# Stand-in products taken out of TensorE's queue in a two-layer decoder trunk

## Chip, cores and metric

The kernel runs on one core of a Trainium2 chip (trn2), in one launch, with all weights in float32 in HBM. The metric is device time in microseconds (us). A measurement is the median of several runs, and one more execution is recorded by the hardware profiler. TensorE's clock has two levels here, 1.2 and 2.4 GHz; the profile gives the granted clock of a stretch as a share of the higher one.

## What is computed

Two layers over 256 positions of width 1024. Both are conditioned on one vector c: each layer has six modulation vectors (shift, scale and gate for the mixer and for the channel part), which come out of a 1024 x 6144 matrix. Layer 0 is stick-breaking attention and a dense SwiGLU of width 2816; layer 1 is latent attention and a top-2-of-8 expert SwiGLU of width 1408.

```python
cond = jax.nn.silu(c)
for layer in range(DEPTH):
    mod = (cond @ ada_w[layer] + ada_b[layer])[:, None, :]
    sh_m, sc_m, g_m, sh_f, sc_f, g_f = jnp.split(mod, 6, axis=-1)
    h = _rmsnorm(x, gn[0]) * (1.0 + sc_m) + sh_m
    ...
    x = x + g_m * _rmsnorm(y, gn[1])
    h = _rmsnorm(x, gn[2]) * (1.0 + sc_f) + sh_f
    if layer % 2 == 0:
        y = _swiglu(h, ffn_w_gu[f], ffn_w_down[f])
    else:
        y = _moe(h, moe_w_router[f], moe_b_router[f], moe_w_gu[f], moe_w_down[f])
    x = x + g_f * _rmsnorm(y, gn[3])
```

The router takes the two best of eight experts for a position, and softmax over their logits gives their weights.

## The kernel before

Five engines each have a program written out by hand; semaphores tie them together, and nothing reorders an engine's instructions. SyncE streams the weights in pieces of 1 MB (128 x 2048 float32) through a ring of six slots; a piece is requested when the slot is counted free (`freed`). ScalarE makes the upper part of a weight piece (`w_hi`, line 557; `m_hi`, line 895), VectorE the lower part (`w_lo`, lines 1049 and 1508), and VectorE's subtraction frees the slot. A product is then three products on TensorE: upper by upper, upper by lower, lower by upper (lines 1687 to 1689, 1722 to 1725, and in the expert stage 2176 to 2197). A float32 product of another kind stands in the profile as two records.

The modulation vectors are not computed on TensorE. VectorE multiplies each ada_w piece by cond and sums it into `acc` (lines 1068, 1084, 1090); TensorE only sums `acc` over its 128 partitions, with products by a tile of ones: line 1813 (first modulation, with line 1807 for the last piece), `mod_columns` (line 1768) and `gate_spread` (line 1778).

A sub-layer begins in this way: VectorE and ScalarE normalise x to `xhat`; TensorE turns it, one half of the positions after the other (`transpose_xhat`, line 1758, which waits for `xhat_done`); VectorE (line 1117) and ScalarE (line 647) apply scale and shift to the turned halves; ScalarE writes the upper part `hT_hi` (line 651) and VectorE the lower part `hT_lo` (line 1122). The first product of the sub-layer waits for `hT_lo`. VectorE first shifts by `mod_mm` (lines 1230, 1145), which TensorE signals after the modulation products.

`keep_clock(n, b)` (line 1745) issues n products of the tile of ones by itself into bank b of PSUM, 128 columns each. Nothing reads them; they have no wait of their own and signal nothing. The calls stand in TensorE's program at these places:

- first modulation: 8 ahead of the transposes (line 1798), 9 ahead of the products of line 1807, which wait for the fourth ada_w piece to land, and 8 behind those of line 1813 (line 1816);
- first layer boundary (attention to SwiGLU of layer 0): 4 and 3 behind the two halves of `mod_columns`, 1 between the two halves of `transpose_xhat`, 5 behind it (lines 1921 to 1925);
- second boundary (layer 0 to layer 1): 4 behind the transposes (line 1961);
- routing: 3 ahead of and 1 behind the first `turn_rows`, which turns x for the router (lines 2113, 2115), 3 behind the router's products (line 2125), and 5 between the small products that count the positions of each expert (lines 2131 to 2134) and the gather by a selection matrix `sel` (line 2146), with which the first expert's rows are fetched (line 2136).

Around the routing VectorE computes logits, ranks and rows in a chain of small instructions (lines 1517 to 1558); `member_ok` starts the small products, `sel0_ok` (line 1551) the gather. After it the expert stage begins: eight visits of 18 weight pieces each, with `xe_hi` and `xe_lo` on the left.

Of the kernel before, what the change touches and what calls it, by code (L numbers as in the profile page):

```python
# [28 lines left out]
P = 128  # L29
# [40 lines left out]
def trunk(nc, x_d, c_d, pos_d, ada_w, ada_b, norm_g, sb_w_in, sb_w_out, mla_w_in, mla_g_q, mla_w_q_up,  # L70
# [83 lines left out]
    with ctx:  # L154
# [3 lines left out]
        def sb(name, shape, dt=F32, at=None):  # L158
            if at is None:
                at = cursor[0]  # L160
                cursor[0] += (4 * piece_elems(shape[1:]) + 31) // 32 * 32
            return nc.alloc_sbuf_tensor_at(name, shape, dt, offset=at)
# [13 lines left out]
        ones = sb("ones", [P, P])  # L176
# [127 lines left out]
        ps = ctx.enter_context(nc.psum_tensor("ps", [P, 8, 512], F32))  # L304
# [116 lines left out]
        def _(sp):  # L421
# [6 lines left out]
            for n, (_, _, src, shape) in enumerate(stream):  # L428
                if n >= R:
                    sp.wait_ge(freed, n - R + 1)  # L430
                for g in gains_at.get(weight_no.get(n), ()):
                    l, w = gates[g]
                    if l:
                        sp.wait_ge(x_done, TC * (w + 1))
                    sp.dma_start(gate[w][:, :], norm_g[l, 2 * w + 1:2 * w + 2, :].broadcast_to([P, D]))\
                        .then_inc(s_gain[w], 16)
                load(sp, n, src, shape)
# [1246 lines left out]
        def _(pe):  # L1684
# [57 lines left out]
                            ins.then_inc(half_way, 1)  # L1742
                ins.then_inc(used, 1)

            def keep_clock(n, b=7):

                for _ in range(n):
                    pe.matmul(ps[:, b, 0:P], ones[:, :], ones[:, :], start=True, stop=True)

            def transpose_xhat(v, b0=0, between=None):  # L1750
                for c in range(TC):
                    if c and between is not None:
                        keep_clock(*between)
                    pe.wait_ge(xhat_done, TC * v + c + 1)
                    for b in range(4):
                        for a in range(2):
                            k = 2 * b + a
                            ins = pe.transpose(ps[:, b0 + b, a * T + c * P:a * T + (c + 1) * P],
                                               xhat[:, c, k * P:(k + 1) * P], ident[:, :])
                        if c + 1 == TC:  # L1760
                            ins.then_inc(tr_done, 1)

            def mod_columns(v, b, parts=range(2), at=0, width=1):

                l, w = divmod(v, 2)
                for s in parts:
                    for k in range(DC):
                        ins = pe.matmul(ps[:, b, at + s * DC + k:at + s * DC + k + width],
                                        acc[:, (3 * w + s) * D + k * P:(3 * w + s) * D + (k + 1) * P],
                                        ones[:, 0:width], start=True, stop=True)  # L1770
                    ins.then_inc(mod_mm, 1)

            def gate_spread(n, b0, parts=range(2)):

                s = 3 * gates[n][1] + 2
                pe.wait_ge(bias_in, 16 * (n + 1))
                for a in parts:
                    ins = pe.matmul(ps[:, b0 + a, :], ones[:, :], acc[:, s * D + a * 512:s * D + (a + 1) * 512],
                                    start=True, stop=True)
                if a == 1:  # L1780
                    ins.then_inc(gate_mm, 1)
# [13 lines left out]
                                   ident[0:NROWS, 0:NROWS])  # L1795
            ins.then_inc(rowsT, 1)
            pe.wait_ge(freed, 1)
            keep_clock(8, 2)
            transpose_xhat(0, 4)

            keep_clock(9, 2)
            n = ada_no[0, 0, 3]
            piece = paired_piece(n, 0, 3)[0]
            wait_piece(pe, n)
# [6 lines left out]
            for s in range(2):  # L1811
                for j in range(4):
                    ins = pe.matmul(ps[:, 3 * s, j * P:(j + 1) * P], first_half[:, s, j * P:(j + 1) * P], ones[:, :],
                                    start=False, stop=j == 3, skip_group_check=True)
                ins.then_inc(mod_mm, 1)
            keep_clock(8, 2)

            def later_mod_columns():
                pe.wait_ge(x47_ok, 2)
# [98 lines left out]
            pe.wait_ge(gate_ok, 1)  # L1918
            pe.wait_ge(freed, ada_no[0, 2, 3] + 1)
            mod_columns(1, 0, (0,), width=P)  # L1920
            keep_clock(4, 1)
            mod_columns(1, 0, (1,), width=P)
            keep_clock(3, 1)
            transpose_xhat(1, 4, (1, 1))
            keep_clock(5, 1)

            M = first["gu"]
            for j in range(FG):
# [23 lines left out]
            for n in range(2):  # L1952
                for c in range(TC):
                    ins = pe.matmul(ps[:, 1, (TC * n + c) * P:(TC * n + c + 1) * P],
                                    trig[:, n, c, :, :].rearrange("p r f -> p (r f)"), ident[:, :],
                                    start=True, stop=True)
            ins.then_inc(trig_mm, 1)
            mod_columns(2, 0, (1,), width=P)
            transpose_xhat(2, 4)
            pe.wait_ge(mod_ok, mod_no[2, 1])  # L1960
            keep_clock(4, 0)
            pe.wait_ge(trigT_ok, 1)

            M = first["mla_in"]
# [34 lines left out]
            for c in range(TC):  # L1999
                for k in range(2):  # L2000
                    ins = pe.matmul(ps[:, 0, T + c:T + c + 1], sq[:, k, c * P:(c + 1) * P], ones[:, 0:1],
                                    start=k == 0, stop=k == 1)
# [9 lines left out]
            n = no_of[M + 4]  # L2012
# [85 lines left out]
            def turn_rows(c):  # L2098
                pe.wait_ge(x_done, TC * 2 + c + 1)
                for b in range(2):  # L2100
                    for a in range(4):
                        k = 4 * b + a
                        ins = pe.transpose(ps[:, 2 * c + b, a * P:(a + 1) * P], x[:, c, k * P:(k + 1) * P], ident[:, :])
                    ins.then_inc(xr_mm, 1)

            def route(c, ks):
                for k in ks:
                    ins = pe.matmul(ps[:, 0, c * LW:(c + 1) * LW].rearrange("p (r e) -> p r e", e=E), xT32[:, c, k, :],
                                    wr_mod[:, k, :].unsqueeze(1).broadcast_to([P, LW // E, E]),
                                    start=(k == 0), stop=(k == DC - 1))  # L2110
                return ins

            keep_clock(3, 5)
            turn_rows(0)
            keep_clock(1, 5)
            pe.wait_ge(mod_r, 2)
            pe.wait_ge(xr_a, 1)
            route(0, range(3))
# [3 lines left out]
            pe.wait_ge(xr_a, 2)  # L2122
            pe.wait_ge(xr_d, 2)
            route(1, range(DC)).then_inc(lg_mm, 1)
            keep_clock(3, 5)
            gate_spread(3, 4)
            pe.wait_ge(member_ok, 1)
            for c in range(TC):
# [4 lines left out]
            for c in range(TC):  # L2133
                ins = pe.matmul(ps[:, 0, 272:272 + E], ones_r[:, :], member[:, c, :], start=(c == 0), stop=(c == TC - 1))
            ins.then_inc(pos_mm, 1)
            keep_clock(5, 6)

            pe.wait_ge(xhat_done, TC * 4)
            for c in range(TC):
# [174 lines left out]
```

## Time and profile before

| | |
|---|---|
| median of 3 runs | 832.69 us (832.5 to 832.72) |
| profiled execution | 832.63 us, its span 831.1 us |
| TensorE busy (products / weight loads) | 804.7 us (97%) / 713.3 us (86%) |
| VectorE, ScalarE, GpSimd busy | 688.9 us (83%), 543.1 us (65%), 31.1 us (4%) |
| data moved by DMA | 284.31 MB, mean 342 GB/s |
| mean granted clock of TensorE | 0.997 |

A span runs from the first to the last instruction of the execution; the device time has a little around it. PE is TensorE, PEld its weight loads, DVE VectorE, ACT ScalarE, POOL GpSimd, SP SyncE. The page gives the busy time of each engine, the chain of work that ended last and the costliest groups of instructions; the trace behind it answers for any stretch. In a timeline a row is an instruction or a run of like ones: start, time from the first start to the last end, engine, line, operation, result and operands, shapes, number of records, and in brackets the idle time before it with what released it. The end of a product includes the time it takes to pass through the array, so two neighbours overlap, and spacing is read from starts. Busy TensorE time counts stand-in products like any others.

### The profile page before, as it was taken

What the parts mean: (1) busy time and instruction counts of PE and PEld (TensorE: products, weight loads), DVE (VectorE), ACT (ScalarE), POOL (GpSimd) and SP (SyncE); (2) the same over time, 40 slices, a digit from 0 to 9 for tenths busy, and PEclk for the clock granted to TensorE, in tenths of its full rate; (3) what the DMA queues carried; (4) which work ended last, traced back from release to release, by engine and by line L of the source; (5) the groups of instructions that cost most, each with busy time, mean ns of one, the idle gap of its engine ahead of it and who ended that gap; (6) DMA issues with size and microseconds to landing.
All of it is one profiled execution on the core that took longest, in us unless ns stands there. A gap on an engine that the chain in (4) does not pass through costs nothing.

```text
span 831.1 us, 12502 instructions
## 1 busy us (share of the span) xinstructions
PE 804.7 (97%) x4692; PEld 713.3 (86%) x4692; DVE 688.9 (83%) x585; ACT 543.1 (65%) x574; POOL 31.1 (4%) x48
## 2 busy tenths in 40 slices
PE   4999999999999999999999999999999999999995
PEld 4999788999999888898878888888888888888884
DVE  4998786788889875779477888888989898898998
ACT  5347846544343433766478797878878797878875
POOL 1000000000000000000002000000000000000130
PEclk9999999999999999999999999999999999999998
DMA  9999685499899997389948999999999999999992
GB/s 342 413 419 367 237 313 193 175 373 361 313 359 394 381 360 271 127 318 420 421 157 291 414 378 422 355 405 367 395 400 356 409 355 420 352 407 399 356 409 79
DMA packets 46794, 284.31 MB, mean 342 GB/s; under 512 B 6029, under 2 KB 6032, under 8 KB 21157
## 3 DMA queue, kind: packets, MB, share of 16 engines
q1 hardware_dynamic: 41002, 269.06, 83.6%
q0 software_dynamic: 3584, 12.60, 3.9%
q10 hardware_dynamic: 2170, 2.13, 0.8%
q8 instruction: 26, 0.43, 0.2%
q14 instruction: 12, 0.09, 0.0%
HBM read 258.09 MB, written 25.17 MB: 341 GB/s over the span
## 4 chain that ended last, share of the span: by engine, by line
PE 78%; DVE 7%; issue 5%; ACT 4%; DMA 4%; POOL 1%; SPq 0%; DVEq 0%; ACTq 0%; POOLq 0%
PE ps L2176 9%; PE ps L2181 9%; PE ps L2177 9%; PE ps L1722 7%; PE ps L1724 7%; PE ps L1725 7%; PE ps L2192 4%; PE ps L2197 4%; PE ps L2193 4%; PE ps L1689 4%; PE ps L1687 4%; PE ps L1688 4%; DMA ring<-in_ada_w 2%; DVE w_lo L1049 2%; DMA y_rows<-ysb 1%
## 5 line engine op out<-in xcount | busy, mean ns | idle before, releaser
L1508 DVE TENSOR_TENSOR w_lo<-ring,w_hi 128x2048 fp32r<-128x2048 f32 (+1 forms) x96 | 210.2, 2201 | 31.2 <-ACT w_hi L895 30.9
L557 ACT ACTIVATE w_hi<-ring 128x2048 fp32r<-128x2048 f32 (+1 forms) x58 | 110.2, 1900 | 152.3 <-PE ps L1725 93.7
L895 ACT ACTIVATE w_hi<-ring 128x2048 fp32r<-128x2048 f32 (+1 forms) x96 | 175.5, 1839 | 9.2 <-PE ps L2181 9.0
L1049 DVE TENSOR_TENSOR w_lo<-ring,w_hi 128x2048 fp32r<-128x2048 f32 (+1 forms) x58 | 131.8, 2272 | 46.0 <-ACT w_hi L557 45.7
L1722 PE MATMUL ps<-hT_hi,w_hi 128*128 128x256 f32 x512 | 146.0, 285 | 1.8 <-DVE hT_lo L1122 1.5
L1724 PE MATMUL ps<-hT_lo,w_hi 128*128 128x256 f32 x512 | 144.9, 283 | 0.0
L1725 PE MATMUL ps<-hT_hi,w_lo 128*128 128x256 f32 x512 | 144.9, 283 | 0.0
L1722 PEld LDWEIGHTS ps<-hT_hi,w_hi 128*128 128x128 f32 x512 | 98.2, 192 | 3.1 <-issue 2.2
L2176 PE MATMUL ps<-w_hi,xe_hi 128*128 128x512 f32 (+1 forms) x256 | 98.2, 384 | 0.6 <-DVE xe_lo L1583 0.6
L1724 PEld LDWEIGHTS ps<-hT_lo,w_hi 128*128 128x128 f32 x512 | 98.2, 192 | 0.2 <-issue 0.2
L1725 PEld LDWEIGHTS ps<-hT_hi,w_lo 128*128 128x128 f32 x512 | 98.2, 192 | 0.0
L1508 DVE TENSOR_TENSOR m_lo<-ring,m_hi 128x1536 fp32r<-128x1536 f32 (+1 forms) x48 | 92.7, 1931 | 4.9 <-ACT m_hi L895 4.9
L2177 PE MATMUL ps<-w_hi,xe_lo 128*128 128x512 f32 (+1 forms) x256 | 96.6, 377 | 0.0
L895 ACT ACTIVATE m_hi<-ring 128x1536 fp32r<-128x1536 f32 (+1 forms) x48 | 77.9, 1624 | 6.8 <-PE ps L2181 5.9
L1068 DVE SCALAR_TENSOR_TENSOR acc<-ring,cond,acc 128x2048 f32<-128x2048 f32 x28 | 65.7, 2348 | 0.9
L2181 PE MATMUL ps<-w_lo,xe_hi 128*128 128x512 f32 (+1 forms) x256 | 65.5, 378 | 0.0
L2176 PEld LDWEIGHTS ps<-w_hi,xe_hi 128*128 128x128 f32 x256 | 48.1, 188 | 8.4 <-issue 0.8
L2177 PEld LDWEIGHTS ps<-w_hi,xe_lo 128*128 128x128 f32 x256 | 48.1, 188 | 7.7
L2181 PEld LDWEIGHTS ps<-w_lo,xe_hi 128*128 128x128 f32 x256 | 47.4, 188 | 7.9
L2192 PE MATMUL ps<-w_hi,eT_hi 128*128 128x512 f32 x128 | 51.4, 402 | 0.0
L2193 PE MATMUL ps<-w_hi,eT_lo 128*128 128x512 f32 x128 | 50.1, 392 | 0.0
L2176 PE MATMUL ps<-m_hi,xe_hi 128*128 128x384 f32 (+1 forms) x128 | 46.9, 366 | 0.0
(352 smaller groups left out, 1409.7 us busy)
## 6 DMA issues: line engine op xcount, KB each, us to landing
ring<-in_moe_w_gu SPq DMA_DIRECT2D x64, 1024.0 KB, 6.9
ring<-in_ada_w SPq DMA_DIRECT2D x48, 1024.0 KB, 6.7
ring<-in_moe_w_down SPq DMA_DIRECT2D x32, 1024.0 KB, 7.3
ring<-in_moe_w_gu SPq DMA_DIRECT2D x32, 768.0 KB, 7.8
ring<-in_ffn_w_gu SPq DMA_DIRECT2D x22, 1024.0 KB, 5.0
ring<-in_sb_w_in SPq DMA_DIRECT2D x12, 1024.0 KB, 9.9
ring<-in_moe_w_down SPq DMA_DIRECT2D x16, 768.0 KB, 6.6
ring<-in_ffn_w_down SPq DMA_DIRECT2D x11, 1024.0 KB, 6.5
```

The lines of the kernel that those rows point to most:

```text
L557: act.activation(w_hi[m % 2][:, 0:cols_n], ring[n % R][:, 0:cols_n], ACT.Copy).then_inc(hi_done, 1)
L895: act.activation(m_hi[k % NB][:, 0:n_c], ring[(N0 + k) % R][:, 0:n_c], ACT.Copy).then_inc(hi_done, 1)
L1049: dve.tensor_tensor(w_lo[m % 2][:, 0:cols_n], ring[n % R][:, 0:cols_n], w_hi[m % 2][:, 0:cols_n].bitcast(F32), ALU.subtract).then_inc(free ...
L1508: dve.tensor_tensor(m_lo[k % NB][:, 0:n_c], ring[(N0 + k) % R][:, 0:n_c], m_hi[k % NB][:, 0:n_c].bitcast(F32), ALU.subtract).then_inc(free ...
L1722: pe.matmul(o, w_h, hT_hi[:, k0 + k, :], start=(begin and k == 0 and f % 2 == 0), stop=False, skip_group_check=True)
L1724: pe.matmul(o, w_h, hT_lo[:, k0 + k, :], start=False, stop=False, skip_group_check=True)
L1725: return pe.matmul(o, w_l, hT_hi[:, k0 + k, :], start=False, stop=(end and k == 3 and f % 2 == 1), skip_group_check=True)
L2176: pe.matmul(o, xe_hi[:, 2 * q + h, :], bh[:, h, s, :], start=q + h == 0, stop=False)
L2177: pe.matmul(o, xe_lo[:, 2 * q + h, :], bh[:, h, s, :], start=False, stop=False)
L2181: ins = pe.matmul(ps[:, 2 * j + s, 0:gw[j]], xe_hi[:, 2 * q + h, :], bl[:, h, s, :], start=False, stop=q == 3 and h == 1)
L2192: pe.matmul(o, eT_hi[:, f, :], bh[:, h, :], start=f == 0, stop=False)
L2193: pe.matmul(o, eT_lo[:, f, :], bh[:, h, :], start=False, stop=False)
```

## The change

Every call of `keep_clock` is taken out, and with them the function and the `between` argument of `transpose_xhat`: 54 instructions of TensorE. No other instruction is changed, on any engine.

```diff
@@ -1742,15 +1742,8 @@
-            def keep_clock(n, b=7):
-
-                for _ in range(n):
-                    pe.matmul(ps[:, b, 0:P], ones[:, :], ones[:, :], start=True, stop=True)
-
-            def transpose_xhat(v, b0=0, between=None):
+            def transpose_xhat(v, b0=0):
                 for c in range(TC):
-                    if c and between is not None:
-                        keep_clock(*between)
                     pe.wait_ge(xhat_done, TC * v + c + 1)
@@ -1795,10 +1788,8 @@
             pe.wait_ge(freed, 1)
-            keep_clock(8, 2)
             transpose_xhat(0, 4)
 
-            keep_clock(9, 2)
             n = ada_no[0, 0, 3]
@@ -1813,7 +1804,6 @@
                 ins.then_inc(mod_mm, 1)
-            keep_clock(8, 2)
@@ -1918,11 +1908,8 @@
             mod_columns(1, 0, (0,), width=P)
-            keep_clock(4, 1)
             mod_columns(1, 0, (1,), width=P)
-            keep_clock(3, 1)
-            transpose_xhat(1, 4, (1, 1))
-            keep_clock(5, 1)
+            transpose_xhat(1, 4)
@@ -1958,7 +1945,6 @@
             pe.wait_ge(mod_ok, mod_no[2, 1])
-            keep_clock(4, 0)
             pe.wait_ge(trigT_ok, 1)
@@ -2110,9 +2096,7 @@
-            keep_clock(3, 5)
             turn_rows(0)
-            keep_clock(1, 5)
             pe.wait_ge(mod_r, 2)
@@ -2122,7 +2106,6 @@
             route(1, range(DC)).then_inc(lg_mm, 1)
-            keep_clock(3, 5)
             gate_spread(3, 4)
@@ -2133,7 +2116,6 @@
             ins.then_inc(pos_mm, 1)
-            keep_clock(5, 6)
```

TensorE's queue in the first modulation, before the change; a wait stands in brackets, `x7` means seven more of the same.

```order
L1748 MATMUL ps<-ones 128x128 [waits freed]
L1748 MATMUL ps<-ones 128x128 x7
L1758 MATMUL ps<-ident,xhat 128x128 [waits xhat_done]
L1758 MATMUL ps<-ident,xhat 128x128 x7
L1758 MATMUL ps<-ident,xhat 128x128 [waits xhat_done]
L1758 MATMUL ps<-ident,xhat 128x128 x7
L1748 MATMUL ps<-ones 128x128 x9
L1807 MATMUL ps<-cond,ring_53 128x128 [waits landed4]
L1807 MATMUL ps<-cond,ring_53 128x128 x7
L1813 MATMUL ps<-ones,acc 128x128 [waits acc_ok]
L1813 MATMUL ps<-ones,acc 128x128 x7
```

The transposes were behind the first eight stand-ins, and the products of line 1807 behind nine more. The same place with the change (its line numbers are lower):

```order
L1751 MATMUL ps<-ident,xhat 128x128 [waits xhat_done,freed]
L1751 MATMUL ps<-ident,xhat 128x128 x7
L1751 MATMUL ps<-ident,xhat 128x128 [waits xhat_done]
L1751 MATMUL ps<-ident,xhat 128x128 x7
L1798 MATMUL ps<-cond,ring_53 128x128 [waits landed4]
L1798 MATMUL ps<-cond,ring_53 128x128 x7
L1804 MATMUL ps<-ones,acc 128x128 [waits acc_ok]
L1804 MATMUL ps<-ones,acc 128x128 x7
L1722 MATMUL ps<-hT_hi,w_hi_55 128x256 [waits hTlo,freed]
```

The transposes now take over the wait for the first freed slot, and the first projection product follows the modulation products directly. TensorE's queue in the second half of the routing, before the change:

```order
L1748 MATMUL ps<-ones 128x128 x3
L1778 MATMUL ps<-acc,ones 128x512 [waits bias_in]
L1778 MATMUL ps<-acc,ones 128x512
L2132 MATMUL ps<-member,before_r 128x8 [waits member_ok]
L2131 MATMUL ps<-member,ones_r 128x8
L2132 MATMUL ps<-member,before_r 128x8
L2134 MATMUL ps<-member,ones_r 128x8 x2
L1748 MATMUL ps<-ones 128x128 x5
L2146 MATMUL ps<-sel_182,xhat 128x128 [waits sel0_ok,xhat_done]
L2146 MATMUL ps<-sel_182,xhat 128x128 x15
```

Three stand-ins come ahead of the gate's products (line 1778) and five ahead of the gather (line 2146). With the change:

```order
L1771 MATMUL ps<-acc,ones 128x512 [waits bias_in]
L1771 MATMUL ps<-acc,ones 128x512
L2115 MATMUL ps<-member,before_r 128x8 [waits member_ok]
L2114 MATMUL ps<-member,ones_r 128x8
L2115 MATMUL ps<-member,before_r 128x8
L2117 MATMUL ps<-member,ones_r 128x8 x2
L2128 MATMUL ps<-sel_182,xhat 128x128 [waits sel0_ok,xhat_done]
L2128 MATMUL ps<-sel_182,xhat 128x128 x15
```

Between the small products and the gather TensorE's queue now holds nothing.

## Rows read from the trace of the kernel before

**Rows 1.** The page, part 4: share of the span, chain that ended last.

```profile
PE 78%; DVE 7%; issue 5%; ACT 4%; DMA 4%; POOL 1%; SPq 0%; DVEq 0%; ACTq 0%; POOLq 0%
```

**Rows 2.** Table of stretches: length, busy per engine, clock, DMA share, GB/s.

```profile
28.00:500.00 472.00, 465.70 (x3025) 422.95 (x3025) 380.95 (x355) 264.89 (x307) 11.71 (x14) 1.00 0.85 323
500.00:800.00 300.00, 300.00 (x1447) 256.04 (x1446) 266.34 (x177) 243.00 (x219) 15.01 (x16) 1.00 0.98 386
```

**Rows 3.** Timeline of TensorE, first modulation: start, length, line, records, [idle before].

```profile
11.84 3.79 PE L1748 MATMUL ps<-ones 128*128 128x128 f32 x16 [3.37 <-DVE acc L1090]
15.41 2.63 PE L1758 MATMUL ps<-ident,xhat 128*128 128x128 f32 x16
17.88 2.17 PE L1748 MATMUL ps<-ones 128*128 128x128 f32 x18
20.14 2.05 PE L1807 MATMUL ps<-cond,ring 128*128 128x128 f32 x16
22.03 1.95 PE L1813 MATMUL ps<-ones,acc 128*128 128x128 f32 x16
23.81 1.95 PE L1748 MATMUL ps<-ones 128*128 128x128 f32 x16
26.08 0.36 PE L1722 MATMUL ps<-hT_hi,w_hi 128*128 128x256 f32 x1 [0.32 <-DVE hT_lo L1122]
```

**Rows 4.** Timelines of ScalarE and VectorE, first modulation.

```profile
13.23 1.15 ACT L703 ACTIVATE xhat<-x,rstd 128x1024 f32<-128x1024 f32 x1
...
24.01 0.16 DVE L1230 TENSOR_TENSOR shift<-ps,cols 128x4 f32<-128x4 f32 x1 [0.41 <-PE ps L1813]
```

**Rows 5.** Timelines of TensorE and VectorE, first layer boundary.

```profile
141.24 1.95 PE L1768 MATMUL ps<-ones,acc 128*128 128x128 f32 x16
...
144.79 1.04 PE L1758 MATMUL ps<-ident,xhat 128*128 128x128 f32 x8
...
146.90 0.35 PE L1722 MATMUL ps<-hT_hi,w_hi 128*128 128x256 f32 x1
...
143.81 0.75 DVE L1106 TENSOR_SCALAR xhat<-x,rstd 128x1024 f32<-128x1024 f32 x1
```

**Rows 6.** Timelines of TensorE and VectorE, second layer boundary.

```profile
344.27 1.04 PE L1758 MATMUL ps<-ident,xhat 128*128 128x128 f32 x8
345.72 1.09 PE L1758 MATMUL ps<-ident,xhat 128*128 128x128 f32 x8 [0.41 <-DVE xhat L1106]
...
348.32 0.35 PE L1722 MATMUL ps<-hT_hi,w_hi 128*128 128x256 f32 x1 [0.62 <-DVE hT_lo L1122]
...
344.91 0.75 DVE L1106 TENSOR_SCALAR xhat<-x,rstd 128x1024 f32<-128x1024 f32 x1
```

**Rows 7.** Timelines of TensorE and VectorE around the routing.

```profile
422.89 1.04 PE L2103 MATMUL ps<-ident,x 128*128 128x128 f32 x8
...
429.44 1.88 PE L1778 MATMUL ps<-acc,ones 128*128 128x512 f32 x4
431.59 0.27 PE L2132 MATMUL ps<-member,before_r 128*128 128x8 f32 x1 [0.28 <-DVE member L1531]
...
434.58 3.81 PE L2146 MATMUL ps<-sel,xhat 128*128 128x128 f32 x32 [1.04 <-DVE sel L1551]
...
421.31 1.28 DVE L1195 SCALAR_TENSOR_TENSOR x<-xhat,rstd,x 128x1024 f32<-128x1024 f32 x1
...
433.82 0.61 DVE L1551 SCALAR_TENSOR_TENSOR sel<-slot_no,row_f,sel 128x128 f32<-128x128 f32 x2
```

**Rows 8.** TensorE: table of stretches (busy, clock, DMA), and last products.

```profile
16.90:825.80 808.90, 798.60 (x4663) 1.00 0.89 343
826.00:831.00 5.00, 0.00 (x0) 0.50 0.56 210
...
821.54 0.70 PE L2240 MATMUL ps<-yl_hi,selT 128*128 128x512 f32 x2 [0.78 <-ACT yl_hi L991]
822.40 0.73 PE L2240 MATMUL ps<-yl_lo,selT 128*128 128x512 f32 x2 [0.16 <-DVE yl_lo L1634]
```

## Prediction, written before the changed kernel was run

> **What bounds the kernel now.** I read the page's chain of waits first: it runs through TensorE for 78% of the span, and through DMA for 4% [rows 1]. Then the table of stretches: TensorE idles for 6.3 us (472.00 less 465.70) of the 472 us between 28 and 500 us, and for nothing between 500 and 800 us [rows 2]. The reader should see that nearly nothing ends TensorE's waits from outside, so a microsecond that TensorE loses or gains on this chain moves everything behind it and reaches the end; I find no transfer with slack enough to swallow it. The busy share doesn't tell which of its products are work: 108 of its records are stand-ins.
>
> Last I read TensorE's granted clock. It is 1.00 (2.4 GHz) from 16.9 to 825.8 us and 0.50 (1.2 GHz) after 826 us [rows 8]. In the first microseconds the column reads 1.00 too, even where nothing runs, so there I go by spacing in TensorE's timeline [rows 3]. The first 16 stand-in records start over 15.41 - 11.84 = 3.57 us, 0.22 us apart; the 16 records of L1813, of the same shape, over 23.81 - 22.03 = 1.78 us, 0.11 us apart. So the engine begins at the low level. The 18 stand-in records from 17.88 us are already at the high one (2.26 us until 20.14). The rise lies among the 16 transposes between: their 2.47 us are 7 at 0.21 and 9 at 0.11 us, so it comes near 16.9 us, 5.1 us after TensorE began to work without a gap.
>
> **The change, place by place.** It removes 54 stand-in instructions, 108 records, and moves nothing else; VectorE's and ScalarE's instructions are the same. What counts is when the work that stays comes ready, and at which clock it runs.
>
> *First modulation (25 instructions).* The transposes need xhat, whose first half ScalarE ends at 13.23 + 1.15 = 14.38 us [rows 4]. They can start a microsecond earlier than at 15.41 us, at the low level: 16 x 0.21 = 3.4 us, done near 17.8 us, as now. Then TensorE has nothing until the ada_w piece lands; the 16 records of L1807 start at 20.14 us now, after the stand-ins are out of the way [rows 3], so no time is won there. These 16 and the 16 of L1813 are what VectorE's first shift at 24.01 us waits for [rows 4], and the first product of the projection starts at 26.08 us. If all 32 run low, they cost 32 x (0.21 - 0.11) = 3.2 us more; if the transposes alone lift the clock and it stays up over the gap of some 2.3 us, nothing. Between these ends I take the row that I have: after a start from idle the clock was back 5.1 us later. From 20.14 us that is 25.2 us; 24 records are through by then (5.1/0.21) and 8 follow at 0.11 us, so the end is 26.1 us instead of 23.8: **+2.3 us**. The last 8 stand-ins, at 23.81 us, cover the 2.1 us in which VectorE and ScalarE modulate, and delay nothing: the first product already waits 0.32 us for VectorE [rows 3]. Without them TensorE idles there, with the clock perhaps falling again; I leave that to the range.
>
> *First layer boundary (13 instructions).* The second group of modulation products would start 8 records, 0.9 us, before 141.24 us and end near 142.1, but VectorE only takes the result up behind xhat, whose second half ends at 143.81 + 0.75 = 144.56 us. The second group of transposes starts at 144.79 us, behind a stand-in [rows 5]. At the second boundary, with no stand-in ahead, that step takes 0.06 us (344.91 + 0.75 to 345.72) [rows 6], so here it could start at 144.62: **-0.2 us**. The five stand-ins behind them fill the wait up to 146.90 us. From 142.1 to 146.9 us TensorE then has only 16 transposes, 1.8 us of work. I charge nothing for the clock, because at the second boundary the clock holds from 344.27 to 348.32 us over transposes, gaps of 0.41 and 0.62 us and eight stand-in records [rows 6]. The bound is a clock that falls: 5.1 us at half speed from the first product, 2.55 us lost.
>
> *Second boundary (4 instructions).* Nothing is won: the product waits for VectorE's hT_lo [rows 6]. TensorE idles from 346.7 to 348.3 us instead of for 0.62 us. Zero, with the same bound of 2.55 us.
>
> *Routing (12 instructions).* x is ready at 421.31 + 1.28 = 422.59 us, and its transposes start at 422.89 us behind three stand-ins [rows 7]; at 0.06 us after x that is **-0.2 us**, passed on through the copies, VectorE's split and the ranking. The next three groups stand where TensorE must wait anyway. Without them the gate's products (1.88 us) end near 430.6 us, the five small products of L2131 to L2134 (8 columns each) take 0.6 us from 431.59, and then nothing until sel at 433.82 + 0.61 = 434.43 us [rows 7]. So within 3.8 us before the gather the engine does 0.6 us of very thin work. The nearest row is the kernel's end: two pairs of products between 821.5 and 823.1 us, then nothing, and by 825.9 us the clock is at 0.50 [rows 8]. I take it that the clock falls here. The price lies between 0 and 2.55 us (the 5.1 us again); the gather's 32 records (3.81 us) are then at half speed, though part of that lies beside ScalarE's copies of the first half: **+2.0 us**.
>
> Sum: 2.3 + 2.0 - 0.2 - 0.2 = **+3.9 us** on the profiled execution's 832.63 us (span 831.1), 836.5 us; the median of the runs shown, 832.69, stands 0.06 us above it, so 836.6 us.
>
> **The rivals.** *The boundaries fall too.* For it: between mod_columns and the products only transposes would be left, 4.8 us at the first and 3.9 us at the second boundary. Against it: the clock held from 344.27 to 348.32 us with little but transposes. It decides if transposes alone don't hold the clock. Price 2.0 us each, as for the routing: 840.6 us; 838.6 if only one falls. The Trainium skill, page "TensorE: Matmul & The Clock Gate", section "Part 4: PE-mode transpose", says that the full clock doesn't engage for transposes, since they don't count as busy in the same way; by that rule this rival is the forecast. The trace is open on it: no stretch of before has transposes alone.
>
> *Only the start pays.* The thin stretch in the routing is too short or the small products hold the clock. For it: a gap of 1.04 us ahead of the gather passes now with the clock at 1.00 [rows 7]. 832.7 + 2.3 - 0.4 = 834.6 us.
>
> *Not slower.* The transposes, which would now run without a gap from 14.4 to 17.8 us, lift the clock as the stand-ins do, it outlives the gap to 20.14 us, and no later gap is long enough. The place is L1807; it decides if the spacing there is 0.11 us from the start. Against it: when the rise came, 5.1 us had been worked, and here it would be 3.4. Then only the gains are left: 832.3 us.
>
> **How the numbers follow.** Forecast 0.42 (836.6 us), boundaries too 0.27 (838.6 to 840.6), only the start 0.18 (834.6), not slower 0.13 (832.3). The range leaves out the last, reaches down to a start that costs 1.3 us without another fall (833.6, less than half of 3.2, the gains of 0.4 taken off) and up to the boundaries case (841.0). No change means within 0.2%, 1.7 us, about what a measurement of this kernel can tell: most of the last case and the cheap end of "only the start", 0.16. Faster by more would take a gain four times the 0.4 us that I find: 0.04. Slower: 0.80.
>
> **What would show it.** Right: L1807 and L1813 spaced 0.21 us apart for most of their 32 records, the first product near 28.4 us; the granted clock 1.00 through both boundaries; a stretch at 0.50 that begins at or before the gather and covers it; the expert stage as long as before. Wrong: L1807 at 0.11 us; 0.50 just behind a boundary (rival 1) or nowhere after the start (rival 2); or an expert stage that shrinks and so hides the delay.

## The result and the profile after

The changed kernel's median is 835.25 us over 22 runs (833.33 to 838.38), against 832.71 us for the kernel before on the same chips (832.45 to 834.65, 22 runs): +2.54 us, a ratio of 1.0031 [1.0022, 1.0041]. The runs lie in groups: 5 of them from 833.33 to 833.90 us, 9 from 834.29 to 835.59, 8 from 836.80 to 838.38. The profiled execution took 837.17 us (span 835.6), so it is one of the upper group, 4.5 us over the profiled execution of before, and its trace shows more loss than the median has.

The page of the changed kernel, busy times and the chain that ended last:

```profile
PE 796.8 (95%) x4584; PEld 704.9 (84%) x4584; DVE 689.1 (82%) x585; ACT 543.1 (65%) x574; POOL 29.2 (3%) x48
...
PE 76%; DVE 9%; issue 5%; ACT 5%; DMA 3%; POOL 1%; SPq 0%; DVEq 0%; ACTq 0%; POOLq 0%
```

The chain is still TensorE's, 76% against 78% [rows 1]. So a delay on TensorE still reaches the end.

The table of stretches of the changed kernel, TensorE alone (start:end, length, busy time and records, granted clock, DMA share, GB/s):

```profile
17.80:21.10 3.30, 1.07 (x10) 1.00 1.02 419
21.20:24.50 3.30, 3.30 (x18) 0.50 1.03 411
24.60:27.90 3.30, 1.20 (x11) 1.00 1.04 414
28.00:31.30 3.30, 3.30 (x17) 0.50 1.03 411
31.40:437.50 406.10, 394.57 (x2647) 1.00 0.83 315
437.60:440.90 3.30, 3.30 (x17) 0.50 0.00 0
441.00:830.00 389.00, 385.09 (x1851) 1.00 0.95 370
```

Before had one stretch at 1.00 from 16.9 to 825.8 us [rows 8]. Here three stretches of 3.3 us at 0.50 (1.2 GHz) interrupt it. Idle time has just preceded each fall: in 17.80:21.10 and in 24.60:27.90 TensorE is busy for 1.07 and 1.20 us only, and ahead of the third fall it is idle for 2.26 us (L2128 in the timeline below). Then, although work is there without a gap, it runs at half speed. Between 31.4 and 437.5 us, both layer boundaries included, the clock holds.

TensorE's timeline of the changed kernel at the places of the change (start, length, line, records, [idle before]):

```profile
14.40 3.55 PE L1751 MATMUL ps<-ident,xhat 128*128 128x128 f32 x16 [6.06 <-ACT xhat L703]
20.18 2.94 PE L1798 MATMUL ps<-cond,ring 128*128 128x128 f32 x16 [2.23 <-DMA ring<-in_ada_w]
22.91 2.74 PE L1804 MATMUL ps<-ones,acc 128*128 128x128 f32 x16
27.75 0.36 PE L1722 MATMUL ps<-hT_hi,w_hi 128*128 128x256 f32 x1 [2.10 <-DVE hT_lo L1122]
...
141.70 3.73 PE L1761 MATMUL ps<-ones,acc 128*128 128x128 f32 x32
...
149.93 0.36 PE L1722 MATMUL ps<-hT_hi,w_hi 128*128 128x256 f32 x1 [1.08 <-DVE hT_lo L1122]
...
351.36 0.35 PE L1722 MATMUL ps<-hT_hi,w_hi 128*128 128x256 f32 x1 [1.51 <-DVE hT_lo L1122]
...
425.66 1.09 PE L2089 MATMUL ps<-ident,x 128*128 128x128 f32 x8 [0.46 <-DVE x L1195]
...
434.45 0.27 PE L2115 MATMUL ps<-member,before_r 128*128 128x8 f32 x1 [0.95 <-DVE member L1531]
...
437.44 5.44 PE L2128 MATMUL ps<-sel,xhat 128*128 128x128 f32 x32 [2.26 <-DVE sel L1551]
...
443.50 0.49 PE L2158 MATMUL ps<-w_hi,xe_hi 128*128 128x512 f32 x1 [0.63 <-DVE xe_lo L1583]
```

The first modulation products of that boundary and the first expert product in before:

```profile
138.56 1.95 PE L1768 MATMUL ps<-ones,acc 128*128 128x128 f32 x16
...
438.97 0.49 PE L2176 MATMUL ps<-w_hi,xe_hi 128*128 128x512 f32 x1 [0.58 <-DVE xe_lo L1583]
```

How far this execution lies behind the one of before at the same work:

| place | before | after | behind |
|---|---|---|---|
| transposes of xhat begin | 15.41 [rows 3] | 14.40 | -1.0 |
| first modulation product | 20.14 [rows 3] | 20.18 | 0.0 |
| first product of the projection | 26.08 [rows 3] | 27.75 | +1.7 |
| modulation products of the first boundary | 138.56 | 141.70 | +3.1 |
| first product after the first boundary | 146.90 [rows 5] | 149.93 | +3.0 |
| first product after the second boundary | 348.32 [rows 6] | 351.36 | +3.0 |
| router's transposes | 422.89 [rows 7] | 425.66 | +2.8 |
| gather | 434.58 [rows 7] | 437.44 | +2.9 |
| first expert product | 438.97 | 443.50 | +4.5 |
| span | 831.1 | 835.6 | +4.5 |

So this execution has three losses and no others. The modulation products lose 1.7 us, the products behind them another 1.5 (3.1 less 1.7; the low stretch from 28.0 us), and the gather 1.6 (5.44 against 3.81 us). The first boundary wins 0.1 us and the routing 0.1 to 0.2. The expert stage is as long as before.

### The profile page after: what moved, and what is told of

Read it like the earlier page. It is cut to its first block, busy times and chain, and to the rows that moved or that the text cites. A ratio compares the mean times of both kernels' runs of the same rounds, so it can differ in the third digit from the quotient of the medians.

```text
span 835.6 us, 12288 instructions
## 1 busy us (share of the span) xinstructions
PE 796.8 (95%) x4584; PEld 704.9 (84%) x4584; DVE 689.1 (82%) x585; ACT 543.1 (65%) x574; POOL 29.2 (3%) x48
## 4 chain that ended last, share of the span: by engine, by line
PE 76%; DVE 9%; issue 5%; ACT 5%; DMA 3%; POOL 1%; SPq 0%; DVEq 0%; ACTq 0%; POOLq 0%
PE ps L2158 9%; PE ps L2159 8%; PE ps L2163 8%; PE ps L1722 7%; PE ps L1724 7%; PE ps L1725 7%; PE ps L2174 4%; PE ps L2179 4%; PE ps L2175 4%; PE ps L1689 3%; PE ps L1687 3%; PE ps L1688 3%; DVE w_lo L1049 2%; DMA ring<-in_ada_w 2%; DMA y_rows<-ysb 1%
```

## The experiments

The theory was that TensorE's clock falls in the first modulation and before the gather, and that this is the whole loss. The rivals: the boundaries fall as well; only the start pays; the loss isn't the clock's. The kernels "of after" put stand-ins back, the others take some out of the kernel before. A job is a set of kernels measured together on one chip, each job on another. Medians are over 11 runs (6 for the second kernel) beside the same job's runs of before: 832.65, 832.8 and 832.8 us for jobs one to three. Each run also lists its mean granted clock. It is 0.996 or 0.997 where the trace shows no fall, and one low stretch takes off 0.5 x 3.3 of some 831 us, 0.002; a low start ahead of the first rise isn't in it. I use it to count falls in executions that have no trace; it doesn't tell their places. By this count 13 of after's 22 runs have one fall (0.994 or 0.995), six have two (0.992 or 0.993) and three have three (0.991, the profiled one among them); none has none.

**Job one: one place at a time.** Kernel 1, of after, with the first modulation's stand-ins back:

```diff
+            keep_clock(8, 2)
             transpose_xhat(0, 4)
+            keep_clock(9, 2)
...
                 ins.then_inc(mod_mm, 1)
+            keep_clock(8, 2)
```

> The 25 stand-ins of the first modulation are back; those of the boundaries and the routing stay out. Theory (the loss is TensorE's clock, in the first modulation and at the gather, and the boundaries are free): the start costs nothing, the gather still runs low, so 832.7 + 1.5 = 834.2 us (833.4 to 834.8), and the profile shows 0.50 in one stretch, around the gather. Rival 1 (the boundaries lose the clock too, in some executions): a median above 834.8 us, or 0.50 behind 147 or 350 us. Rival 2 (the start alone costs): 832.3 to 832.7 us.

Measured: 833.61 us (833.23 to 836.18), ratio 1.0019 [1.0010, 1.0028]. Its table of stretches (columns as above):

```profile
16.00:434.90 418.90, 406.23 (x2745) 1.00 0.84 321
435.00:438.30 3.30, 3.30 (x18) 0.50 0.26 35
438.50:827.00 388.50, 384.43 (x1845) 1.00 0.95 370
```

The start is whole, and one fall remains, over the gather. As expected. TensorE's timeline there:

```profile
434.27 5.44 PE L2138 MATMUL ps<-sel,xhat 128*128 128x128 f32 x32 [2.26 <-DVE sel L1551]
439.76 0.50 PE L2168 MATMUL ps<-w_hi,xe_hi 128*128 128x512 f32 x1
```

The gather is as long as in after, but here the clock falls 0.7 us into it, and the first expert product follows without a wait. It lies 0.8 us behind before (438.97), where the gather lay 0.3 ahead (434.58): this fall costs 1.1 us, the one in after 1.6 to 1.7. Three of the 11 runs reach 835.4 to 836.2 us, two of them with a mean clock of 0.990, and a fourth has 0.992, which is more than the one fall (0.995 in the profiled execution).

Kernel 2, of after, with the gather's five back:

```diff
             ins.then_inc(pos_mm, 1)
+            keep_clock(5, 6)
```

> Only the 5 stand-ins ahead of the gather are back. Theory: the gather runs at full clock, what is left is the start, so the changed kernel's 835.25 less about 1.3: 834.0 us (833.2 to 834.8), with 0.50 only before 35 us in the profile. Rival 2 (the gather costs nothing, since ScalarE's copies cover it): 835.2 us, as the changed kernel. Rival 1 (boundaries): 0.50 behind 147 or 350 us.

Measured: 836.57 us (834.05 to 837.37), ratio 1.0039 [1.0026, 1.0052]: a miss. TensorE's timeline in this kernel:

```profile
14.50 3.65 PE L1758 MATMUL ps<-ident,xhat 128*128 128x128 f32 x16 [6.07 <-ACT xhat L703]
20.29 3.79 PE L1805 MATMUL ps<-cond,ring 128*128 128x128 f32 x16 [2.14 <-DMA ring<-in_ada_w]
23.86 3.00 PE L1811 MATMUL ps<-ones,acc 128*128 128x128 f32 x16
28.97 0.35 PE L1722 MATMUL ps<-hT_hi,w_hi 128*128 128x256 f32 x1 [2.10 <-DVE hT_lo L1122]
```

and its table of stretches:

```profile
29.50:32.80 3.30, 3.30 (x18) 0.50 1.04 414
33.00:828.00 795.00, 782.38 (x4519) 1.00 0.89 341
```

The gather's five hold the gather in this execution, as the theory says. What missed is the start, the same code as in after: here the first 16 modulation products run at 0.22 us each, all low, so the first product comes 2.9 us late, and then the fall behind it costs 1.5 more. The same program can lose 3.1 us at the start (after's trace) or some 4.4 us (this one).

Kernel 3, of after, with both back (the two diffs above together):

> The 25 stand-ins of the start and the 5 ahead of the gather are back; the 17 of the boundaries and 7 of the routing (3, 1 and 3) stay out. Theory: nothing is lost, and the 0.2 to 0.4 us remain that work no longer waits behind stand-ins: 832.3 us (832.0 to 832.8), clock 1.00 throughout until the end. Rival 1: some executions with a boundary at 0.50 and a median of 833 to 835 us.

Measured: 834.05 us (832.22 to 835.54), ratio 1.0012 [1.0003, 1.0021]; 4 of the 11 at 832.22 to 832.41. A miss on the median. The profiled execution is one at 834.05 us, and its clock never falls:

```profile
16.90:825.60 808.70, 793.68 (x4614) 1.00 0.89 344
```

Its work is 0.2 us ahead of before's until the end (gather at 434.39 us), and then the last accumulating DMA lands late. The DMA issues of this kernel and of before, then VectorE's timeline in both:

```profile
macc<-y_of POOLq DMA_DIRECT2D x1, 512.0 KB, 6.1
```

```profile
macc<-y_of POOLq DMA_DIRECT2D x1, 512.0 KB, 4.6
```

```profile
820.44 1.41 DVE L1645 SCALAR_TENSOR_TENSOR macc<-ps,wt_last,macc 128x512 f32<-128x512 f32 x2 [1.80 <-DMA macc<-y_of]
```

```profile
819.13 1.41 DVE L1645 SCALAR_TENSOR_TENSOR macc<-ps,wt_last,macc 128x512 f32<-128x512 f32 x2 [0.29 <-DMA macc<-y_of]
```

6.1 us from issue to landing instead of 4.6: VectorE waits 1.80 us instead of 0.29, and the execution ends 1.3 us later. So this execution's loss isn't the clock's, and nothing ties it to the change: in after's trace, and in every other one kept, this DMA takes 4.6 us. Of the other six runs above 833 us one has the same mean clock of 0.996; the other five have 0.994 or 0.995, a fall. Where, no trace shows: the boundaries' stand-ins and the other seven of the routing are still out here. The next kernel tests the boundaries; no kernel takes out the seven alone. So on the median the theory doesn't account for the whole loss: with both places back 1.4 us are left, from falls that no trace places and, in one or two runs, from the late DMA. In the four clean runs the kernel is some 0.3 us faster than before, which is what the two gains of the prediction add up to.

Kernel 4, of before, without the 17 at the two boundaries:

```diff
             mod_columns(1, 0, (0,), width=P)
-            keep_clock(4, 1)
             mod_columns(1, 0, (1,), width=P)
-            keep_clock(3, 1)
-            transpose_xhat(1, 4, (1, 1))
-            keep_clock(5, 1)
+            transpose_xhat(1, 4)
...
             pe.wait_ge(mod_ok, mod_no[2, 1])
-            keep_clock(4, 0)
```

> As the kernel before, with only the 17 stand-ins of the two layer boundaries out. Theory: 832.6 us (832.3 to 832.9), clock 1.00 at both boundaries. Rival 1: above 833.2 us, with 0.50 behind 147 or 350 us in the profile.

Measured: 832.64 us (832.42 to 833.92), ratio 1.0004 [0.9995, 1.0012]. The profiled execution holds its clock throughout:

```profile
16.10:824.90 808.80, 795.67 (x4633) 1.00 0.89 344
```

8 of the 11 runs are at 832.4 to 832.9 us, and 3 at 833.8 to 833.9 with a mean clock of 0.994 or 0.995, one fall, whose place no trace shows. So the boundaries' stand-ins are not needed in most executions and may save 1.3 us in some; before itself had no such run among the 29 of this job, but 6 of 33 and 3 of 33 in the next two.

**Job two: the parts of the start, the gather, and why the boundaries hold.** Kernel 5, of after with the gather's five and the start's first 17 (8 and 9) back, so that only the last 8 of the start are missing:

> The first 17 stand-ins (8 ahead of the transposes, 9 ahead of L1807) and the 5 ahead of the gather are back; the 8 behind the modulation products stay out, and so do the boundaries'. It prices the idle time ahead of the first product alone. Theory (the modulation products run at the full clock again, but while VectorE and ScalarE modulate the clock can fall, as at 28.0 to 31.4 us in the changed kernel): some executions as the kernel with start and gather back (832.3 us), some up to 1.7 us above, median 832.3 to 834.1. Rival (only what TensorE does before the modulation products counts): no execution with 0.50 before 35 us, median as that kernel's.

Measured: 833.16 us (832.44 to 836.89), ratio 1.0009 [0.9999, 1.0019]. No fall at the start in the profiled execution (first product at 26.21 us, behind 2.10 us of idle time), but one at the gather, with its five in place. TensorE's timeline and, behind it, the stretch:

```profile
432.06 1.36 PE L1748 MATMUL ps<-ones 128*128 128x128 f32 x10
434.46 5.44 PE L2138 MATMUL ps<-sel,xhat 128*128 128x128 f32 x32 [1.04 <-DVE sel L1551]
```

```profile
434.60:437.90 3.30, 3.30 (x17) 0.50 0.02 5
```

So the idle time before the first product alone costs little at the median: 0.4 us over before, 0.7 if one counts that this kernel also has the gains (0.3 us, third kernel), with an interval that includes no change. Part of that is not TensorE's: in some runs of this kernel and the next up to 0.6 us more than the usual 1.6 lies outside the span. By the spans the median is 831.1 us, 0.2 under before's 831.3, which with the gains leaves 0.1. Kernel 3, with eight stand-ins more, measured 834.05 us in job one, on another chip, so medians of eleven runs don't price eight stand-ins. And five stand-ins don't hold the gather in every execution.

Kernel 6, of after with the gather's five and the start's last 8 back, so that the first 17 are missing:

> The reverse: the 8 stand-ins behind the modulation products and the 5 ahead of the gather are back, the first 17 stay out. It prices the modulation products at the low clock alone. Theory: L1807 and L1813 run low for part or all of their 32 records, 0.6 to 3.2 us, and nothing falls ahead of the first product: median 833.5 to 835.0 us, the first product at 26.7 to 29.2 us. Rival (the transposes lift the clock and it stays up): 832.3 us.

Measured: 834.31 us, ratio 1.0018 [1.0008, 1.0028], in three groups: 832.68 to 832.91 (3 runs), 833.88 to 834.31 (3), 835.44 to 835.75 (5). The profiled one is at 834.18 us. TensorE's timeline and, behind it, the stretches:

```profile
20.22 2.69 PE L1805 MATMUL ps<-cond,ring 128*128 128x128 f32 x16 [2.25 <-DMA ring<-in_ada_w]
22.70 2.98 PE L1811 MATMUL ps<-ones,acc 128*128 128x128 f32 x16
...
27.79 0.36 PE L1722 MATMUL ps<-hT_hi,w_hi 128*128 128x256 f32 x1 [0.32 <-DVE hT_lo L1122]
```

```profile
18.10:21.40 3.30, 1.18 (x10) 1.00 1.04 426
21.50:24.80 3.30, 3.30 (x17) 0.50 1.01 404
```

It is after's start without the fall behind it: +1.7 us at the first product. The lowest group lost nothing there (mean clock 0.996, spans of 830.9 us against 831.3 in before). The highest has a mean clock of 0.996 or 0.997, no recorded fall, and is 2.7 us over before, 2.4 by the spans: a start that stays low through nearly all of the 32 products, as the trace of the second kernel shows it (2.9 us late at the first product), fits that; no execution of this group has a trace. So the modulation products cost 0 to 3 us; at the median it is 1.5 over before, 1.8 with the gains counted (by the spans 1.2 and 1.5).

Kernel 7, of before, without the gather's five:

```diff
             ins.then_inc(pos_mm, 1)
-            keep_clock(5, 6)
```

> As the kernel before, with only the 5 stand-ins ahead of the gather out. Theory: the gather's 32 records run partly at 0.50, the first expert product comes 0.5 to 2.0 us later: 833.2 to 834.5 us. Rival (ScalarE's copies cover the slower gather): 832.7 us even with 0.50 in the profile.

Measured: 834.00 us (832.50 to 834.95), ratio 1.0015 [1.0006, 1.0024]; 9 of 11 runs have a mean clock of 0.992 to 0.995. The profiled one is one of the other two: the gather takes 3.81 us at 434.94 us, behind a gap of 2.26 us, with the clock up. So the gather's five are worth 1.2 us at the median, and 9 executions of 11 have a fall (6 of 33 in before). That these falls are at the gather is not shown in this kernel; the traces of after and of kernel 1 show it there.

Kernel 8, of before, without the boundaries' 17 and with the modulation products there one column wide instead of 128 (one column is all that is read, so nothing of the result is left out):

```diff
-            mod_columns(1, 0, (0,), width=P)
+            mod_columns(1, 0, (0,))
...
-            mod_columns(2, 0, (1,), width=P)
+            mod_columns(2, 0, (1,))
```

> As the kernel with only the boundaries' 17 stand-ins out, and the 64 products of mod_columns at the two boundaries write 1 column instead of 128 (of the 128 only one is read). It tells why the boundaries held. Theory: the wide modulation products and the transposes together kept the clock; with narrow ones the clock falls at one or both boundaries in most executions, 832.6 + 1.5 to 3 = 834 to 835.6 us, with 0.50 starting between 142 and 150 or 344 and 352 us. Rival (the transposes alone hold it): 832.6 us or a little less, 1.00 throughout.

Measured: 834.20 us (833.13 to 834.95), ratio 1.0011 [1.0002, 1.0020], all 11 mean clocks at 0.990 to 0.995, so a fall in every execution. TensorE's timeline and, behind it, the stretches of this kernel at the first boundary:

```profile
139.84 2.60 PE L1768 MATMUL ps<-ones,acc 128*128 128x1 f32 x22
143.37 1.32 PE L1758 MATMUL ps<-ident,xhat 128*128 128x128 f32 x8 [0.93 <-DVE xhat L1106]
144.87 1.97 PE L1758 MATMUL ps<-ident,xhat 128*128 128x128 f32 x8 [0.19 <-DVE xhat L1106]
```

```profile
142.00:144.00 2.00, 1.07 (x10) 1.00 0.00 0
144.10:150.90 6.80, 5.96 (x28) 0.50 0.01 2
```

The first row holds the last 22 of the 32 records. With wide products, in kernel 4, the last 22 took 2.62 us, so they are no quicker narrow; yet the clock falls at 144.1 us and stays low for 6.8. So the products that compute 127 columns nobody reads are themselves stand-ins, and the first boundary holds without its 13 because of them. The second boundary is another matter: in this execution it holds with narrow products and without its four:

```profile
340.00:352.00 12.00, 10.07 (x75) 1.00 0.52 175
```

**Job three: can before be trimmed?** Kernel 9, of before, without the three ahead of the router's transposes and the one between the first boundary's transposes:

```diff
-            transpose_xhat(1, 4, (1, 1))
+            transpose_xhat(1, 4)
...
-            keep_clock(3, 5)
             turn_rows(0)
```

> As the kernel before, without the 3 stand-ins ahead of the router's first transposes and the 1 between the two halves at the first boundary: the only four that were seen to hold back work. Theory (they cost 0.2 to 0.3 us at the routing and up to 0.2 at the boundary, and the clock doesn't need them): 832.35 us (832.2 to 832.6) in most executions, 0.3 us under the kernel before. Rival (each stand-in that goes lets the clock fall in more executions): a median at or above that of the kernel before.

Measured: 832.48 us, ratio 0.9996 [0.9987, 1.0005]. 10 runs at 832.29 to 832.64, and one, the profiled, at 834.17 us with the gather low (5.44 us). The two gains are there in ten runs, but too small to be told from no change.

Kernel 10, the same with 9 stand-ins instead of 5 ahead of the gather and 6 instead of 4 at the second boundary:

> The same four out, and more where TensorE waits anyway: 9 instead of 5 ahead of the gather, 6 instead of 4 at the second boundary. Theory: no execution with the clock at 0.50 before the end, so 832.3 to 832.6 us throughout, without the executions at 833.9 to 834.6 us that the kernel before shows on some chips. Rival (more stand-ins delay the gather): 0.2 us or more above the kernel with the four out.

Measured: 832.48 us, ratio 0.9995 [0.9986, 1.0004]; 832.27 to 832.86 but for one run at 833.71 us, and a mean clock of 0.995 in two. The gather now follows 18 records without a gap and takes 3.81 us in the profiled execution. More stand-ins don't rule out a fall somewhere. No version beats before by more than can be measured.

Kernel 11, of before, without the start's first 8:

> As the kernel before, with only the 8 stand-ins ahead of the first transposes out; the 9 behind the transposes stay. Theory (the transposes lift the clock by themselves near 17.8 us in some executions, and in the others the 9 stand-ins run at the low level, 0.43 us each, and end near 21.6 us, so that L1807 is late as well): two groups of executions, 832.6 and 833.5 to 835.5 us. Rival (transposes don't count, the clock rises only behind the stand-ins): all executions above 834 us.

Measured: 832.94 us (832.53 to 834.42), ratio 1.0003 [0.9994, 1.0012]. In the profiled execution (833.48 us) the 18 stand-in records behind the transposes start 0.21 us apart until near 20.4 us, and the products follow a microsecond late:

```profile
14.52 3.65 PE L1758 MATMUL ps<-ident,xhat 128*128 128x128 f32 x16 [6.06 <-ACT xhat L703]
17.96 3.34 PE L1748 MATMUL ps<-ones 128*128 128x128 f32 x18
21.14 1.95 PE L1806 MATMUL ps<-cond,ring 128*128 128x128 f32 x16
```

Kernel 12, of before, without the 9 between the transposes and the products:

> As the kernel before, with only the 9 stand-ins between the first transposes and L1807 out. TensorE idles there for 2.2 us at the full clock. Theory (a gap of that length lets the clock fall in some executions, as the idle time at 25.5 to 27.7 us did in the changed kernel): 832.6 us in some and up to 1.7 us more in others, median 832.6 to 834.2. Rival (the gap is too short): 832.7 us in all.

Measured: 832.76 us, ratio 1.0006 [0.9997, 1.0015]: 7 runs at 832.61 to 832.78 and 4 at 834.17 to 834.31 with a mean clock of 0.994. Where no fall follows, the products start at 20.31 us behind 1.68 us of idle time, and nothing is lost.

## Why the prediction was right, and where its terms were off

*Direction and place.* Right: slower, by the clock, at the start and at the gather, with the boundaries held and the expert stage unchanged. 835.25 us lies 1.35 us under the 836.6 forecast; the profiled execution, 837.17, 0.57 us above it. The number alone would not have told the forecast from the rival *only the start pays* (834.6 us), which lies nearer to the median; the low stretch over the gather in the traces of after and kernel 1 does. That the profiled execution comes so near is partly luck: two terms that were too large there (2.3 and 2.0 for 1.7 and 1.6 us) and a fall of 1.5 us that was left out of the sum make up for each other.

*The start, +2.3 us for the products.* The mechanism was read partly wrong. In after's trace the products did not begin at the low level: the clock rose at some 17.7 us, where the trace's record of it begins, and fell at 21.1 us, so about half of the 32 ran low, not 24, and the first product came at 27.75 instead of 28.4 us: +1.7. The step that failed is the 5.1 us from a start to the rise, taken as a constant from one row. By the spacing of the records the rise came some 2.9 us after the first record in the fifth kernel's trace (the 16 stand-ins start over 15.13 - 11.91 = 3.22 us: some 14 at 0.21 us), and some 6 us after it in the eleventh's (14.52 to near 20.4 us: 12 of the 18 stand-in records at 0.21 us from 17.96 on); in after's it is 3.3 us (17.7 less 14.40). With it goes the size of a fall: a low stretch in these traces lasts some 3.3 us, which cost 1.1 to 1.7 us, but for one of 6.8 us; the prediction had 5.1 and 2.55. In other executions the start costs nothing, as it seems: after's five lowest runs, with one fall each, are at the times of kernel 1, whose start is whole (833.33 to 833.90 against 833.23 to 833.65 us in seven of its 11); none of the five has a trace.

*The idle time before the first product.* Left to the range, and it took 1.5 us in after's trace and in that of the second kernel, but 0.4 to 0.7 of the median in the fifth, by the spans 0.1. It belonged in the sum with the chance of the fall.

*The gather, +2.0 us.* Mis-sized: 1.6 us where the clock falls at its start (5.44 less 3.81), 1.1 where it falls 0.7 us into it (kernel 1), and 1.2 at the median of the kernel without the gather's five. That part of it lies beside ScalarE's copies was right, and how large that part is depends on where in the gather the fall comes.

*The boundaries, 0.* Right for the profiled execution and for 8 runs of 11. The reason given, that the clock held at the second boundary over little but transposes, doesn't carry over to the first: there the wide products ahead of the transposes hold it, as the kernel with narrow products shows, in whose trace the second boundary holds even so. Rival one may happen in a minority of executions: three of 11 have one fall in the kernel without the 17, but no trace shows it at a boundary.

*The gains, -0.2 and -0.2 us.* Right in kind, a little large: 0.1 at the boundary and 0.1 to 0.2 at the routing in after's trace, and 0.3 together in the clean runs of the third kernel.

*Not slower.* Half of its mechanism came true: the 16 transposes without a gap did lift the clock in after's trace: the 16 products of L1798 start over 22.91 - 20.18 = 2.73 us, where 16 low ones take 3.4, and the fall comes only at 21.1 us. It outlived the gap of 2.23 us by no more than a microsecond. The Trainium skill, page "TensorE: Matmul & The Clock Gate", section "Part 4: PE-mode transpose", says that the full clock doesn't engage for transposes. The traces of after and of the sixth kernel speak against that as a rule (rises at 17.7 and near 18.0 us, with nothing but 16 transposes run), those of the second and eleventh are in line with it (still low at 20.3 and 18.0 us). The measurements decide: here transposes alone can lift the clock, and don't do so every time. The kernel writes them as `pe.transpose`; the trace lists them as MATMUL and doesn't tell in which mode they ran.

*What the sum should have been.* Each fall was taken as certain. It has a price (1.1 to 1.7 us, the start's products up to 3) and a share of the executions. For the gather this adds up: 1.2 less the gains of 0.3 is 0.9, and the first kernel, which has just that, measured 0.96. That leaves 2.54 - 0.96 = 1.6 us for the start. Its parts alone gave 1.8 and 0.7, which don't add to that; by the spans they gave 1.5 and 0.1, which do. But the second kernel, with the start of after and the gather held, has a median above after's, with intervals that overlap, so that the sum comes out may be chance. How often each fall occurs in after's own 22 runs is not known: the mean clocks count the falls, but don't place them.

What stays open: why the same program's clock rises and falls at other moments in other executions; whether the routing's other seven stand-ins hold anything (with them out, the gather fell in kernel 5 over its own five, and kernel 3 has five runs with a fall); where the executions without a trace lost their time, of which only the mean clock is known; and what makes the accumulating DMA take 4.6 or 6.1 us.

## What to carry to other kernels

A stand-in product is worth the fall that it prevents times the share of executions in which the clock would fall there, so time each place alone over more than the ten runs used here, whose medians don't add up to better than about 1 us, and read the mean clock of every run beside one trace. Products that compute unread columns can be stand-ins too; whoever narrows them can take the clock's support away at a place that holds today, as at the first boundary. A stand-in that stands ahead of ready work costs its own length (0.2 us here), so put it where TensorE waits anyway.

## What the runs showed of the hardware that was not expected

The clock's level isn't fixed by the program: the same start, 16 transposes and a gap of 2.1 to 2.25 us, left the modulation products at the high level first in two traces (after, the sixth kernel) and low throughout the first 16 in a third (the second kernel). Even the kernel before, with all its stand-ins, has a mean clock of 0.994 or 0.995 in 6 of 33 runs of job two, which took 833.9 to 834.6 us instead of 832.8.

A fall shows in the work that follows it, not in the idle time ahead of it: each low stretch of after begins with a long row of products waiting for nothing, 3.3 us busy of 3.3.

One 512 KB accumulating DMA at the kernel's end took 6.1 us instead of 4.6 in one execution of the 14 traced, with the clock at 1.00 throughout, and moved the end by 1.3 us, as much as a fall. A single time of 834 us doesn't tell the two apart; the mean clock (0.996 there) does. A late first rise leaves it at 0.996 too: 833.48 us in kernel 11's trace.
